# An encoder layer in split float32: joint column pairs with low halves over the raw weights and a fifth quad of seven block products

### What is the reference?

```python
def windowed_gqa(h, w_in, q_g, k_g, sink, w_out):
    u = h @ w_in                     # 256 x 4096 @ 4096 x 10240
    q, k, v, z = jnp.split(u, [Q_W, Q_W + KV_W, Q_W + 2 * KV_W], axis=-1)
    ...                              # RMS norm of q and k per head, banded softmax with ALiBi and a sink
    return (o * jax.nn.silu(z)) @ w_out

def per_layer_embed(x, p_i, norm_g, w_gate, w_proj):
    gate = jax.nn.sigmoid((rms_norm(x, norm_g) @ w_gate).astype(jnp.float32))
    return x + (p_i @ w_proj) * gate.astype(x.dtype)

def reference(x, p, ...):            # DEPTH = 1
    h = rms_norm(x, norm_g[0])
    x = x + windowed_gqa(h, attn_w_in[0], ...)
    return per_layer_embed(x, p[0], ...)
```

### What does the change do?

In the joint pairs the low half of a unit is written over its own raw weights (`raw_lo` and `w_lo` share memory with `weights`), so a buffer is loaded again when TensorE has finished the unit (`pe_half`), and no longer when the low half exists. There are now four sets of buffers for raw weights and low halves, one for sums, and four sets for high halves. Quad 4 joins the quads of seven. The order of the quads, the sets that they use and the steps at which attention and sums are issued come from new tables; the combined input tiles of quads 2 and 4 are copied into the free part of `w_lo` at the start; the products of a pair are gathered at the start of the next.

```diff
-JOINT = (0, 1, 2, 3, 4, 5, 7, 6, 9, 8, 11, 10, 13, 12, 14, 15)
-JOINT_SEVEN = (6, 8, 10, 12)
-JOINT_SETS = (4, 0, 2, 4, 0, 2, 0, 4, 0, 2, 0, 4, 0, 2, 0, 2)
+JOINT = (0, 1, 11, 9, 3, 2, 7, 12, 10, 13, 6, 4, 5, 8, 14, 15)
+JOINT_SEVEN = (4, 6, 8, 10, 12)
+J_LEAD, J_SUMS_LEAD = 1.5, 1
+JOINT_LOW = (0, 1, 3, 2, 0, 1, 3, 2, 1, 3, 2, 1, 3, 0, 1, 3)
+JOINT_TOP = (3, 0, 1, 0, 1, 2, 0, 1, 0, 3, 0, 0, 2, 0, 2, 1)
+JOINT_SUMS = (0, 4, 0, 4, 2)
+JOINT_SUMS_TOP = (2, 1, 2, 3, 3)
+J_SUMS_AT = ((4, 4, 2), (3, 2, 1), (2, 1, 1), (4, 4, 2), (2, 1, 1))
+STEPS_PE = {'queries': 0, 'scores0': 3, 'gate': 4, 'scores1': 4, 'probs0': 6, 'heads0': 9, 'probs1': 11, 'heads1': 13}
+STEPS_ACT = {'product': 0, 'squares': 3, 'queries': 3, 'sigmoid': 5, 'exp0': 7, 'probs0': 9, 'exp1': 13, 'heads0': 14, 'probs1': 17, 'heads1': 19, 'bias': 36, 'kv': 38}
+STEPS_DVE = {'products': 0, 'queries': 0, 'gates': 2, 'means': 3, 'low': 4, 'gated': 4, 'rows0': 6, 'max0': 7, 'outputs': 7, 'sum0': 7, 'rows1': 8, 'probs0': 8, 'max1': 10, 'sum1': 15, 'probs1': 15, 'kv': 38}
...
             def load_joint(c, q, moved):
...
-                    if q.raw_free[h] is not None:
-                        sp.wait_ge(lo_done, c * J_UNITS + (U_PAIR + q.raw_free[h]))
+                    if first and q.low in (LOW_A, LOW_B):
+                        sp.wait_ge(lo_done, U_PAIR + q.low_free[h])
+                    else:
+                        sp.wait_ge(pe_half, c * J_UNITS + (U_PAIR + q.low_free[h]))
...
+            def place_combinations():
+                act.wait_ge(pe_half, U_PAIR)
+                for i in (2, 4):
+                    for part in range(2):
+                        last = nc.scalar.activation(placed_at[i][part], ext_at[i][part].bitcast(F32), ACT.Copy)
+                last.then_inc(ext_placed, 1)
...
             def joint_sums_1(c, q, moved):
...
+                if q.sums_opens:
                     dve.wait_ge(probs_tp, c * 2 + 2)
                 else:
-                    before = [p for p in J_NEXT if p.seven and p.nth == q.nth - 1][0]
-                    dve.wait_ge(lo_done, c * J_UNITS + (U_PAIR + before.unit + 4))
+                    dve.wait_ge(pe_half, c * J_UNITS + (U_PAIR + q.sums_free))
...
-                nc.vector.tensor_tensor(T_joint[:, 1:3, :], b[:, 1:3, :], b[:, 0:1, :].to_broadcast([P, 2, N]), ALU.subtract)\
+                nc.vector.tensor_tensor(sums[:, 1:3, :], b[:, 1:3, :], b[:, 0:1, :].to_broadcast([P, 2, N]), ALU.subtract)\
                   .then_inc(joint_sums, 1)
...
+                nc.vector.tensor_tensor(joint_low(low, u, moved)[:, cols], joint_raw(low, moved)[:, u, cols],
+                                        joint_top(q, h)[:, cols].bitcast(F32), ALU.subtract).then_inc(lo_done, 1)
```

More of the change, by code:

```diff
@@ L113 @@
     unit: int
-    raw: int
-    slots: tuple
     flip: bool = False
     nth: int = 0
-    slot_free: tuple = ()
-    raw_free: tuple = ()
-    raw_nth: int = 0
+    low: int = 0
+    low_free: tuple = ()
+    low_nth: int = 0
+    top: int = 0
+    top_free: tuple = ()
+    top_opens: bool = False
+    sums: int = 0
+    sums_free: int = 0
+    sums_opens: bool = False
+    sums_top: int = 0
+    sums_top_free: tuple = ()
+    sums_top_opens: bool = False
+    opens: bool = False
     @property
@@ L138, in parts, with joint_plan @@
         return [(2 * self.i + h, 0), (2 * self.i + h, 1)]
[L141 to L145, removed]
+def joint_plan(turns):
+    top_free = [(-3, -2), (-1, 0), (-5, -5), (-3, -3)]
+    low_free = [(-3, -2), (-1, 0), (-3, -2), (0, 0), (0, 0)]
+    for turn in range(turns):
         quads, unit, nth = [], 0, 0
         for pos, i in enumerate(JOINT):
[L148 to L159, removed]
+            q = Joint(pos, i, i in JOINT_SEVEN, unit, turns == 1, nth, JOINT_LOW[pos])
+            nth += q.seven
@@ L175 @@
-J_FIRST, J_NEXT = joint_plan(True)[0], joint_plan(False)[0]
-J_UNITS = sum(q.units for q in J_NEXT)
-J_SLOT_FREE = joint_plan(False)[1]
-J_LOADS = {k: sum(q.raw == k for q in J_NEXT) for k in (0, 2, RING)}
+        used = set()
+        for q in quads:
+            for part in range(q.units // 2):
+                k = JOINT_SUMS_TOP[q.nth] if part else JOINT_TOP[q.pos]
+                opens = (k == TOP_Q or k == TOP_P and q.unit > STEPS_PE["probs0"]) and k not in used
+                if k == TOP_Q or q.unit > STEPS_PE["probs0"]:
+                    used.add(k)
+                if part == 0:
+                    q.top, q.top_free, q.top_opens = k, top_free[k], opens
+                else:
+                    q.sums_top, q.sums_top_free, q.sums_top_opens = k, top_free[k], opens
+                top_free[k] = (q.unit + 2 * part + (2 if q.by_tile else 1), q.unit + 2 * part + 2)
@@ new lines, in joint_plan @@
+        events = [(q.pos - J_LEAD, 0, q) for q in quads] + [(q.pos - J_SUMS_LEAD, 1, q) for q in quads if q.seven]
+        used, low_nth = set(), [0] * 4
+        for _, kind, q in sorted(events, key=lambda e: e[:2]):
+            if kind:
+                k = JOINT_SUMS[q.nth]
+                q.sums, q.sums_free, q.sums_opens = k, low_free[k][1], k == LOW_SUMS and k not in used
+                low_free[k] = (q.unit + 3, q.unit + 4)
+            else:
+                k = q.low
+                q.low_free, q.opens = low_free[k], k not in used
+                low_nth[k] += 1
+                q.low_nth = low_nth[k]
+                low_free[k] = (q.unit + (2 if q.by_tile else 1), q.unit + 2)
+            used.add(k)
@@ new lines, in joint_plan @@
+        top_free = [tuple(f - unit for f in t) for t in top_free]
+        low_free = [tuple(f - unit for f in t) for t in low_free]
+    return quads, top_free, low_free
+J_FIRST = joint_plan(1)[0]
+J_NEXT, J_TOP_FREE, J_LOW_FREE = joint_plan(2)
+J_UNITS = sum(q.units for q in J_NEXT)
+J_LOADS = [sum(q.low == k for q in J_NEXT) for k in range(4)]
+J_LAST = [q for q in J_NEXT if q.seven][-1]
+J_SUMS_LAST = ([q for q in J_NEXT if q.seven and q.sums == LOW_SUMS] or [J_LAST])[-1]
+J_SUMS = 3 * len(JOINT_SEVEN)
@@ L179, with joint_sums_schedule @@
+def joint_sums_schedule():
+    at = {}
+    for q in J_NEXT:
+        if q.seven:
+            for step, ahead in enumerate(J_SUMS_AT[q.nth]):
+                at.setdefault(q.unit - ahead, []).append((step, q))
+    return at
 N_JOINT = N_KV - 1
@@ L306, in plan @@
         free = list(low_free)
[L307 to L310, removed]
+        if free[SET_STAGE] is None or q.pair == 0 and (SET_STAGE, q.stage) not in used:
+            free[SET_STAGE] = (stage_from, stage_from)
+        if free[SET_SUMS] is None or q.pair == 0 and (SET_SUMS, q.stage) not in used:
+            free[SET_SUMS] = (sums_from, sums_from)
         if kind:
-            k = min(range(6), key=lambda k: (free[k][1], k != SUMS))
+            k = min(range(6), key=lambda k: (free[k][1], k != SET_SUMS))
             q.sums, q.sums_free = k, low_free[k][1] if low_free[k] else 0
@@ L421, in ext7, with ext_joint @@
             top, low = moved_at[i] if moved and i in moved_at else ext_at[i]
+            return top[:, k * P:(k + 1) * P], low[:, k * P:(k + 1) * P]
+        def ext_joint(i, k, moved):
+            top, low = placed_at[i] if i in placed_at else moved_at[i] if moved and i in moved_at else ext_at[i]
             return top[:, k * P:(k + 1) * P], low[:, k * P:(k + 1) * P]
@@ L442, in joint_raw, with joint_low, joint_unit, joint_top @@
         def joint_raw(k, moved):
[L444 to L447, removed]
+            if k == LOW_SUMS:
+                return at(5632, 2048).rearrange("q (h n) -> q h n", h=2)
+            if k == LOW_STAGE:
+                low = 6144 if moved else 5120
+                return stage[:, low:low + 2048].rearrange("q (h n) -> q h n", h=2)
+            return low_raw[:, 0:2, :] if k == LOW_C else raw[:, 2 * k:2 * k + 2, :]
+        def joint_low(k, u, moved):
+            if k == LOW_SUMS:
+                return arena_mid[:, 256 + 1024 * u:1280 + 1024 * u]
+            if k == LOW_STAGE:
+                if moved:
+                    return ext_stage[:, u, :]
+                return ext_stage[:, 0, :] if u else wp_lo.rearrange("q a n -> q (a n)")
+            return w_lo[:, u, :] if k == LOW_C else raw_lo[:, 2 * k + u, :]
+        def joint_unit(q, h):
+            return (q.low, h) if h < 2 else (q.sums, h - 2)
+        def joint_top(q, h):
+            k, u = (q.top, h) if h < 2 else (q.sums_top, h - 2)
+            return w_hi[:, 2 * k + u, :] if k < TOP_Q else (slot_lo if u else slot_hi)[4 + k - TOP_Q]
+        def joint_cols(q, h):
+            return slice(N, 2 * N) if q.seven and h == 0 else slice(0, 2 * N)
         low_src = [raw[:, 0:2, :], raw[:, 2:4, :], low_raw[:, 0:2, :], low_raw[:, 2:4, :],
@@ L551, in encoder_layer, with joint_landed @@
         raw_in += [sem(f"raw_in{k}") for k in (4, 5)]
-        low_in = [sem(f"low_in{k}") for k in range(RING)]
-        landed = [raw_in[0:2], raw_in[2:4], low_in[0:2], low_in[2:4], raw_in[4:6]]
```

(138 more changed lines are left out.)

122 lines of the change are left out of this document (60 added, 62 removed).

### Where does the old version spend its time?

How to read it: one execution, slowest core, us unless ns; L and a number is a source line. 1 busy time by engine, 2 the same in 40 slices (tenths; PEclk the granted TensorE clock), 3 DMA queues, 4 the chain that set the end, 5 groups by cost and what they waited for, 6 DMA issues and landing times.

```text
span 1629.4 us, 21698 instructions
## 1 busy us (share of the span) xinstructions
PE 1620.5 (99%) x7494; PEld 1350.4 (83%) x7494; DVE 1363.0 (84%) x1698; ACT 978.4 (60%) x1392; POOL 32.4 (2%) x30
## 2 busy tenths in 40 slices
PE   9999999999999999999999999999999999999998
PEld 7888888888888888888888888888888888888887
DVE  6778867778787877868787789999989978999999
ACT  6654555556665665656666655656665756666664
POOL 1010000000000000000000000000000000000000
PEclk9999999999999999999999999999999999999999
DMA  8766665646556564755555576667676666757664
GB/s 310 220 183 187 200 214 161 206 141 219 166 162 191 172 200 145 221 163 183 179 154 181 187 219 218 235 194 258 196 256 206 228 211 184 252 187 238 224 207 130
DMA packets 132751, 325.39 MB, mean 200 GB/s; under 512 B 10560, under 2 KB 15168, under 8 KB 132672
## 3 DMA queue, kind: packets, MB, share of 16 engines
q1 hardware_dynamic: 130720, 320.64, 61.2%
q0 software_dynamic: 816, 3.15, 1.1%
q10 hardware_dynamic: 1136, 0.57, 0.1%
HBM read 315.93 MB, written 8.39 MB: 199 GB/s over the span
## 4 chain that ended last, share of the span: by engine, by line
PE 93%; DVE 5%; issue 1%; ACT 1%; DMA 0%; SPq 0%; DVEq 0%; ACTq 0%
PE bank L2290 12%; PE bank L2293 12%; PE bank L2292 12%; PE bank L2397 12%; PE bank L2399 12%; PE bank L2400 12%; PE bank L2087 3%; PE bank L2088 3%; PE bank L2089 3%; PE bank L2161 2%; PE bank L2162 2%; PE bank L2163 2%; PE bank L2224 1%; PE bank L2142 1%; DVE raw_lo L1764 1%
## 5 line engine op out<-in xcount | busy, mean ns | idle before, releaser
L2290 PE MATMUL bank<-w_lo,aT_hi 128*128 128x512 f32 x588 | 231.0, 393 | 0.0
L2293 PE MATMUL bank<-w_hi,aT_lo 128*128 128x512 f32 x588 | 229.2, 390 | 0.0
L2292 PE MATMUL bank<-w_hi,aT_hi 128*128 128x512 f32 x588 | 229.0, 389 | 0.0
L1455 DVE TENSOR_TENSOR w_lo<-weights,w_hi 128x1024 fp32r<-128x1024 f32 x119 | 145.4, 1222 | 86.8 <-ACT w_hi L862 86.8
L2399 PE MATMUL bank<-w_hi,aT_hi 128*128 128x512 f32 x454 | 176.7, 389 | 0.0
L2400 PE MATMUL bank<-w_hi,aT_lo 128*128 128x512 f32 x454 | 176.7, 389 | 0.0
L862 ACT ACTIVATE w_hi<-weights 128x1024 fp32r<-128x1024 f32 x119 | 125.5, 1055 | 68.1 <-PE bank L2293 65.3
L983 ACT ACTIVATE w_hi<-weights 128x1024 fp32r<-128x1024 f32 (+1 forms) x134 | 126.9, 982 | 55.0 <-PE bank L2400 28.6
L2293 PEld LDWEIGHTS bank<-w_hi,aT_lo 128*128 128x128 f32 x588 | 110.4, 188 | 23.4
L2290 PEld LDWEIGHTS bank<-w_lo,aT_hi 128*128 128x128 f32 x588 | 110.5, 188 | 22.5 <-DVE w_lo L1455 0.2
L2292 PEld LDWEIGHTS bank<-w_hi,aT_hi 128*128 128x128 f32 x588 | 110.5, 188 | 21.6
(11 more groups left out here) (503 smaller groups left out, 3974.5 us busy)
## 6 DMA issues: line engine op xcount, KB each, us to landing
weights<-in_w_in_dram SPq DMA_DIRECT2D x262, 512.0 KB, 3.8
weights<-in_w_gate_dram SPq DMA_DIRECT2D x106, 512.0 KB, 4.7
weights<-in_w_out_dram SPq DMA_DIRECT2D x102, 512.0 KB, 4.5
stage<-in_w_in_dram SPq DMA_DIRECT2D x56, 512.0 KB, 3.7
stage<-in_w_out_dram SPq DMA_DIRECT2D x26, 512.0 KB, 4.7
stage<-in_w_gate_dram SPq DMA_DIRECT2D x22, 512.0 KB, 4.8
arena<-in_x_dram SPq DMA_DIRECT2D x4, 1024.0 KB, 6.3
out_dram<-arena SPq DMA_DIRECT2D x4, 1024.0 KB, 5.1
```

Of the source, the lines that this page charges most:

```text
L1455: nc.vector.tensor_tensor(dst, src, top, ALU.subtract).then_inc(lo_done, 1)
L2290: nc.tensor.matmul(ps, ahi, wlo, start=touched[k] == 0, stop=False)
L2292: nc.tensor.matmul(ps, ahi, whi, start=False, stop=False)
L2293: return nc.tensor.matmul(ps, alo, whi, start=False, stop=touched[k] == J_TOTAL[k])
```

### How long did it take before?

| | before |
|---|---|
| median of 3 runs | 1631.75 us (1631.04 to 1632.74) |
| the profiled execution | 1631.17 us, span 1629.4 us |
| TensorE busy | 1620.5 us (99%) |
| VectorE busy | 1363.0 us (84%) |
| ScalarE busy | 978.4 us (60%) |
| chain that ended last | PE 93%, DVE 5%, issue 1%, ACT 1% |

### What was predicted before the run?

The prediction took TensorE to bound the joint stage, busy 100 of 100 us. From 1631.75 us it took 8.2 us for removed matmuls and added 1.0 us for stalls, giving 1624.5 us, range 1622.5 to 1629.0 us.

### Did it help?

The edit hardly moved the run time (+0.4%).

The changed kernel takes 1638.61 us in the median of six runs (1635.35 to 1640.48), against 1631.51 us for the kernel before in the runs beside it: 1.004 times as long, with an interval of 1.0027 to 1.0053. It was forecast to be 7 us faster and is 7.1 us slower.

What follows compares the result with a forecast made beforehand.

Steps and rivals of the forecast that it cites:

- The saving of 8.2 us: Joint pairs: a fifth quad removes three matmuls from each of seven pairs, at 0.389 us each, 8.2 us off TensorE.
- The time that a unit gives: First sums of a pair: about 3.2 us of VectorE work just fits before the eleventh unit ends its 4.7 us.
- An allowance of 1 us for waits: Whole run, above all the joint stage's start: small stalls were allowed 1 us, added to the time.
- the mechanism: Joint loads: a load now waits until TensorE has finished with the quad whose low half lies over the same buffer.
- The strongest way against: Joint pairs: waits cost TensorE over 1.2 us in each of seven, ending at 1633 us; same 0.07, slower 0.06.
- Throughput on VectorE: Joint pairs: about 4.5 us more VectorE work in some 93 us, share from 0.77 to 0.83, no limit.

### Why was the prediction wrong?

**The main cause.** The kernel became 7.1 us slower because the new tables gave one set of buffers twice in a row to different uses, and the load into it came too late in each of the seven joint pairs. Quad 8's raw weights shared a set with the sums of an earlier quad of seven, quad 6, so the last of their load began when TensorE had done with those sums (387.0 us in the second pair) and landed at 392.1 us. VectorE had reached quad 8's first sums at 389.9 us and stood there for 2.3 us (1.8 to 3.3 us over the seven pairs), with a low half that TensorE needed behind it. TensorE then stalled twice in a pair, by 0.58 and 0.90 us with the late next start; added from the starts, 10.5 us in seven pairs. Exchanging quad 8's two sets alone brought the kernel from 1638.61 to 1629.97 us. Leaving the load late and moving the sums one place back in VectorE's order brought it to 1631.04 us, which shows that the order is the link.

The fifth quad's work on VectorE is the other half of it. With that quad taken back and the tables left as they were, VectorE stood even longer at quad 8's sums, 3.4 to 4.0 us in a pair, and yet TensorE's regular stalls were nearly gone: VectorE was further ahead. The kernel took 1637.87 us all the same, with 21 matmuls back, some 4 us lost in the one pair where two loops meet and, in the profiled execution, 1.9 us before the first pair. Moving the split of the next K and V from the end of a pair back to its middle, with the load still late, gave 1635.09 us: the second of the two stalls left the list of waits and the first stayed. So each piece of work that VectorE has there adds to what the late load costs. With the load in time the fifth quad's work costs no stall at all: with both late loads mended TensorE waited at no joint product.

**The saving of 8.2 us was mis-sized.** The forecast took 21 matmuls at the 0.389 us that the profile shows as a duration. They overlap: starts lie 0.227 us apart, so 21 of them are 4.8 us. With both late loads mended, five quads of seven took 1626.42 us and four took 1631.27 us, 4.85 us apart. In their traces a pair takes 92.9 and 93.6 us: 0.7 us apart, three matmuls at 0.227 us. The profile before shows it already: 470 matmuls in a window of 100 us do not fit at 0.389 us each. The Trainium skill, in "TensorE: Matmul & The Clock Gate", section "Back-to-back issue gap", says that the spacing is what matters for sustained throughput and gives about 216 ns for 512 columns as the isolated gap at the full clock, and about 131 ns in a stream of weight loads and matmuls. This trace agrees as to which quantity counts and measures 0.227 us here, near the first figure and not the second. With 4.8 us in place of 8.2 us and all else as forecast the sum gives 1628 us, still within the range of 1622.5 to 1629.0 us.

**The time that a unit gives was mis-sized by the same error, and luck covered it.** The forecast saw a risk at the first sums of a pair, which must wait until TensorE has finished the tenth unit: it weighed 3.2 us of VectorE's work (sums and a low half) against 4.7 us for the 12 matmuls of the eleventh unit, and said that it just fits. At 0.227 us the 12 matmuls take 2.7 us, and it would not have fitted. The trace has VectorE waiting there for TensorE in all seven pairs (11.1 us in total) and yet no stall of TensorE: TensorE does six matmuls of the attention, 1.4 us, ahead of the eleventh unit, and so comes to the low half 0.7 us after it is ready, in each pair (in the third it is ready at 450.29 us and used at 450.98 us). The forecast had not counted them. The regular stalls came 42 and 50 us later in the pair.

**An allowance of 1 us for waits, against 12.4 us.** This is the step that turned the sign. The forecast named the mechanism, a load that must now wait for TensorE, and did not follow the table from one use of a set to the next. Followed, the table says it: set 0 goes to quad 6's sums until TensorE has finished 28 units, and quad 8's first sums are issued at unit 32 of VectorE, which runs ahead of TensorE and was there some 3 us later; a load of 5.1 us does not fit between. The strongest way against that the forecast named, waits of over 1.2 us in each pair and 1633 us, is what happened in kind, with 1.5 us in a pair; the time passed 1633 us because 3.4 us less were saved than forecast and the waits came to 12.4 us in all. Slower had been given a chance of 0.06.

**Throughput on VectorE was no limit, as forecast.** The forecast put its share at 0.83 (its own sum, 4.5 us in 93 on top of 0.77, gives 0.82). With both loads mended it is busy for 83 to 86 of 100 us in the joint stage while TensorE is busy for 100. What failed was its order, at a place where it had little lead. The Trainium skill, in "TensorE: Matmul & The Clock Gate", section "Architectural detail: the array is 16× 32×32, not 1× 128×128", calls VectorE's queue a strict FIFO. The trace agrees: the low half that TensorE waited for began at 393.36 us, behind the sums that began at 392.22 us, though its own inputs had been ready before 389.9 us.

**A smaller cause, shown as well.** Where the pairs pass from one loop to the next, the first load of the pair stood behind a wait that only another buffer needs. The kernel before had that wait too, but gathered a pair's products at the end of the pair; the change put them behind the next pair's first low half, and so behind the late load. Moving the wait, on top of the exchanged sets, brought the kernel from 1629.97 to 1626.42 us; the two figures come from different chips, and by the ratios to the kernel before it is 0.9987 against 0.9966. In the two traces that pair takes 95.8 and 92.9 us, 2.9 us apart: the stall of 2.1 us and smaller waits behind it. What the rest, some 0.7 us, is stays open.

### What carries over to other kernels?

Take the price of a matmul from the distance of two starts, or from how many fit in a window, and never from the duration that a pipelined engine is shown with. When a change lets a buffer go only after its reader, write down for each buffer when it is free, add the landing time, and compare that with the first reader in program order, which may be a preparing step several units ahead of the consumer. A wait on an in-order engine delays all that stands behind it, so a step whose data may be late belongs behind the steps that others need now.

### What did the runs show of the hardware?

The granted clock of TensorE fell once after a single stall within a busy stream. In the kernel with four quads of seven and the new tables, starts lay 2.18 us apart at 603.27 us (0.227 us is usual); from 604.8 us on the starts were 0.427 us apart and the granted clock went from 1.00 (2.4 GHz) to 0.50 (1.2 GHz), until about 608 us. The matmuls from 604.8 to 608 us took nearly twice their time, which cost some 1.7 us on top of the stall of 2 us. In the kernel with exchanged sets a distance of 2.32 us at the same place brought no fall. One such event was seen in one trace, so that the stall brought it on is not shown; whether it is behind the wider scatter of the changed kernel (1635 to 1640 us, against 1631 to 1633 us before) was not tried.
